# Streaming weights from two planes: 256 rows of 4 KB for 128 rows of 8 KB

### What is the reference?

```python
h = rmsnorm(x, norm_mix_g[l])
proj = h @ w_in[l]
q, kv, nsa_g, u, v, merge_g = jnp.split(proj, split_points, axis=-1)
...
merged = g[:, :, 0] * (o_a @ w_proj_a[l]) + g[:, :, 1] * (o_b @ w_proj_b[l])
x = x + merged @ w_mix_out[l]
...
x = x + mo @ w_mo[l]
hf = rmsnorm(x, norm_ffn_g[l])
gt, up = jnp.split(hf @ w_ffn_in[l], 2, axis=-1)
x = x + (jax.nn.silu(gt) * up) @ w_ffn_out[l]
return rmsnorm(x, norm_final_g)
```

### What does the change do?

In memory a moving granule is no longer 128 rows of 2048 values, but two planes of 128 rows of 1024 values: plane 0 holds each partition's first two pieces, plane 1 its other two. The DMA reads both planes into the same tile; the tile's contents and every other instruction are the same. Stationary granules keep their form.

```diff
-        stream[name] = dram("w_" + name, [blocks, KSTEPS[name], P, 2048])
+        stream[name] = dram("w_" + name, [blocks, KSTEPS[name], 2, P, 1024])
...
-                    sp.dma_start(raw[SLOT[s]][:], stream[name][j, k]).then_inc(landed[SLOT[s]], 16)
+                    if name in KSTEPS:
+                        planes = stream[name][j, k].rearrange("h p n -> p h n")
+                        sp.dma_start(raw[SLOT[s]][:].rearrange("p (h n) -> p h n", h=2), planes).then_inc(landed[SLOT[s]], 16)
+                    else:
+                        sp.dma_start(raw[SLOT[s]][:], stream[name][j, k]).then_inc(landed[SLOT[s]], 16)
...
     def moving(w):
         k, n = w.shape
-        return np.ascontiguousarray(w.reshape(k // 512, 4, P, n // 512, 512).transpose(3, 0, 2, 1, 4)).reshape(n // 512, k // 512, P, 2048)
+        return np.ascontiguousarray(w.reshape(k // 512, 2, 2, P, n // 512, 512).transpose(4, 0, 1, 3, 2, 5)).reshape(n // 512, k // 512, 2, P, 1024)
```

### What does the profiler show before the change?

How to read it: one execution, slowest core, us unless ns; L and a number is a source line. 1 busy time by engine, 2 the same in 40 slices (tenths; PEclk the granted TensorE clock), 3 DMA queues, 4 the chain that set the end, 5 groups by cost and what they waited for, 6 DMA issues and landing times.

```text
span 946.5 us, 9924 instructions; the slowest of 8 cores (933.8 to 946.5 us)
## 1 busy us (share of the span) xinstructions
PE 791.5 (84%) x3884; PEld 625.2 (66%) x3884; DVE 708.5 (75%) x555; ACT 577.6 (61%) x465; POOL 128.0 (14%) x87
## 2 busy tenths in 40 slices
PE   3788999898899999859999999977777677677776
PEld 1467788687688677649888877755555455455554
DVE  4987944246767888779997599977787787777875
ACT  5345444234565875666776589766766666666664
POOL 5960302200000008950000000000000000000000
PEclk9989989899999999979999999999999999999997
DMA  8557655665877995689999899999999999999992
GB/s 269 196 169 248 204 201 217 218 204 198 304 278 265 327 375 198 231 277 341 295 345 353 314 332 343 343 343 331 347 343 334 329 348 343 325 348 344 344 342 113
DMA packets 38782, 273.96 MB, mean 289 GB/s; under 512 B 4432, under 2 KB 4944, under 8 KB 5712
## 3 DMA queue, kind: packets, MB, share of 16 engines
q1 hardware_dynamic: 37440, 271.14, 83.3%
q10 hardware_dynamic: 1296, 2.18, 0.8%
HBM read 272.78 MB, written 0.52 MB: 289 GB/s over the span
## 4 chain that ended last, share of the span: by engine, by line
PE 40%; DMA 35%; DVE 13%; POOL 5%; ACT 5%; issue 2%; SPq 0%; ACTq 0%; POOLq 0%; DVEq 0%
DMA raw<-w_out 11%; DMA raw<-w_gt 10%; DVE lo L907 8%; PE banks L490 7%; DMA raw<-w_up 7%; PE banks L491 7%; PE banks L514 6%; PE banks L516 6%; PE banks L515 6%; ACT hi L735 4%; DMA raw<-w_kv 4%; DVE h_lo L911 3%; PE banks L527 2%; POOL sqm_one L1163 2%; POOL sqm_sum L1166 2%
## 5 line engine op out<-in xcount | busy, mean ns | idle before, releaser
L907 DVE TENSOR_TENSOR lo<-raw,hi 128x2048 fp32r<-128x2048 f32 (+1 forms) x253 | 578.7, 2305 | 159.9 <-ACT hi L735 158.9
L735 ACT ACTIVATE hi<-raw 128x2048 fp32r<-128x2048 f32 (+1 forms) x257 | 473.1, 1853 | 249.7 <-PE banks L516 73.8
L490 PE MATMUL banks<-hi,st_b 128*128 128x512 f32 x416 | 169.7, 408 | 52.5 <-DVE lo L907 36.9
L491 PE MATMUL banks<-lo,st_b 128*128 128x512 f32 x416 | 163.0, 392 | 0.0
L490 PEld LDWEIGHTS banks<-hi,st_b 128*128 128x128 f32 x416 | 78.1, 188 | 89.1 <-issue 69.2
L514 PE MATMUL banks<-h_hi,hi 128*128 128x512 f32 x192 | 80.5, 419 | 32.6 <-DVE h_lo L911 21.2
L490 PE MATMUL banks<-hi,ff_st 128*128 128x512 f32 x176 | 73.1, 415 | 36.7 <-DVE lo L907 21.8
L490 PE MATMUL banks<-hi,st_a 128*128 128x512 f32 x208 | 85.3, 410 | 4.4 <-DVE lo L907 3.9
L491 PEld LDWEIGHTS banks<-lo,st_b 128*128 128x128 f32 x416 | 78.2, 188 | 13.8
L491 PE MATMUL banks<-lo,st_a 128*128 128x512 f32 x208 | 82.4, 396 | 0.0
L515 PE MATMUL banks<-h_lo,hi 128*128 128x512 f32 x192 | 77.7, 405 | 0.0
(11 more groups left out here) (203 smaller groups left out, 905.9 us busy)
## 6 DMA issues: line engine op xcount, KB each, us to landing
raw<-w_gt SPq DMA_DIRECT2D x44, 1024.0 KB, 31.9
raw<-w_up SPq DMA_DIRECT2D x44, 1024.0 KB, 32.6
raw<-w_out SPq DMA_DIRECT2D x44, 1024.0 KB, 33.7
raw<-w_merge SPq DMA_DIRECT2D x32, 1024.0 KB, 8.4
raw<-w_mix SPq DMA_DIRECT2D x16, 1024.0 KB, 11.2
raw<-w_kv SPq DMA_DIRECT2D x12, 1024.0 KB, 7.4
raw<-w_v SPq DMA_DIRECT2D x8, 1024.0 KB, 7.0
raw<-w_q SPq DMA_DIRECT2D x8, 1024.0 KB, 9.0
```

What stands on the lines that cost most here:

```text
L490: pe.matmul(acc((name, j)), st, w_hi[:, 512 * i:512 * i + 512], start=k == 0, stop=False)
L491: mm = pe.matmul(acc((name, j)), st, w_lo[:, 512 * i:512 * i + 512], start=False, stop=k == kn - 1)
L735: act.activation(hi[i % HI_SLOTS][:, part], raw[SLOT[s]][:, part], ACT.Copy).then_inc(hi_done, 1)
L907: dve.tensor_tensor(lo[SLOT[s]][:, part], raw[SLOT[s]][:, part], hi[i % HI_SLOTS][:, part].bitcast(F32), ALU.subtract).then_inc(lo_done, 1)
```

### How fast was the old version?

| | |
|---|---|
| measured time | 946.05 us, median of 3 (943.69 to 958.16) |
| span of the profiled execution, slowest core | 946.5 us (all cores 933.8 to 946.5) |
| TensorE, VectorE, ScalarE, GpSimd busy | 84%, 75%, 61%, 14% |
| bytes moved, packets | 273.96 MB, 38,782 |
| chain that ended last | PE 40%, DMA 35%, DVE 13%, POOL 5%, ACT 5% |
| in it, by line | `w_out` 11%, `w_gt` 10% and `w_up` 7% DMA; VectorE `lo` 8% |
| issue to landing of a `w_gt`, `w_up`, `w_out` granule | 31.9, 32.6, 33.7 us |

### Did it help?

Change in run time: +0.86%.

| | before | after |
|---|---|---|
| measured time, median | 945.82 us | 953.66 us |
| ratio, 95% interval | 1 | 1.0086 [1.0066, 1.0106] |
| span of the profiled execution, slowest core | 946.5 us | 952.9 us |
| packets, bytes | 38,782, 273.96 MB | 67,966, 273.96 MB |
| issue to landing of a `w_gt`, `w_up`, `w_out` granule | 31.9, 32.6, 33.7 us | 22.9, 22.4, 22.9 us |

The kernel became about 8 us slower, a real difference well under 2%.

What follows compares the result with a forecast made beforehand. The prediction took the weight stream to bound the kernel from about 470 to 920 us. The doubled rows' 22 ns would mostly hide in a wait of 60 to 80 ns per 8 KB, leaving a few microseconds: 949 us, range 938 to 978.

Steps and rivals of the forecast that it cites:

- That the stream bounds the kernel from about 470 us on, and that the change costs little before: From about 470 to 920 us the weight stream binds, DMA engines 98 to 100% busy; before, slack or bursts make fetch speed matter little.
- That a row's own cost is some 22 ns: In the DMA queues, a line through 381 ns per 8 KB row and 105 ns per 1.9 KB row leaves about 22 ns.
- That the cost hides in the wait of the rows for something outside the engines: In the saturated stretch, 60 to 80 ns of every 8 KB is waiting, probably for memory; 22 ns more work fits in.
- The bursts of 410 to 437 GB/s: For some 8 us near 350 us, engines held this rate with 8 KB rows, taken to show 340 GB/s is not their limit.
- That the time would be 949 us, 3 more than before: Whole kernel: most of the added row cost hidden, a few microseconds left, 949 us; within 2% had chance 0.62.
- The rival named beside it, that the cost adds to the wait and gives 972 us: Saturated stretch: two rows take 403 ns against 381, 450 us become 476; slower by over 2% had chance 0.30.

### Why the time came out in the range, and which step failed

The main cause of the 8 us: a row costs its DMA engine about 9 ns whatever its length, and this comes on top of the time in which rows wait. Doubling the rows took the median from 309 ns per 8 KB to twice 159 ns, and the mean from 383 to 391 ns. The stream bounds the kernel in its last 118 MB, and these took 370.6 us instead of 364.5, 6.1 us more. That is all of what the profiled executions differ by, 940.2 and 946.3 us as means over their cores; the remaining 2 us or so between the medians of all runs were not traced to a place. Rows of 2 KB, the same cost taken three times instead of once, made the last 118 MB 27 us longer, where 25 to 27 were expected, and layouts that kept rows of 8 KB but moved them in memory stayed within 0.1% of the time before.

- **That the stream bounds the kernel from about 470 us on, and that the change costs little before: the second is right, the first about 90 us too early.** The shares given for it, TensorE at 72 to 77 us of 100, are those from 600 us on; from 470 to 600 us TensorE is busy 124 us of 130. The chain of the kernel before, by line, from 470 to 600 us and from 600 to 900 us:

```profile
by line: DVE lo L907 25.1%; PE banks L490 13.0%; PE banks L491 11.7%; PE banks L514 8.0%; PE banks L515 7.4%; PE banks L516 7.4%; ACT hi L735 6.6%; PE banks L541 4.4%; PE banks L527 4.2%; issue 3.4%; PE banks L704 1.5%; PE banks L722 1.2%;
by line: DMA raw<-w_out 35.1%; DMA raw<-w_gt 33.0%; DMA raw<-w_up 22.6%; DVE lo L907 4.6%; ACT hi L735 4.2%; PE banks L490 3.3%; PE banks L491 2.5%; issue 1.4%; PE banks L527 0.3%; SPq L426 0.1%
```

The first line has no DMA among the largest parts, though the DMA engines were 98% busy there. From the 5th to the 140th MB, which arrives at about 560 us, the stream took 538.3 us before and 538.4 us after, and all of the traced loss lies behind that. So the cost counts over about 365 us and not 450.
- **That a row's own cost is some 22 ns: mis-sized.** A straight line through the mean times of the 8 KB rows of one queue and the 1.9 KB rows of another gave it, and both means hold waits. The medians of the same trace, 84 ns at 2 KB and 309 ns at 8 KB, give 9 ns.
- **That the cost hides in the wait of the rows for something outside the engines: wrong, this is the step that failed.** If it had been so, what the mean time of a row has above the median would have shrunk by the rows' cost. It was 74 ns per 8 KB before and 73 after, 76 with 4 KB rows and a small gap, and 78 with 2 KB rows. With 2 KB rows the mean rose by 31 ns, of which 27 are the rows' own. The bursts of 410 to 437 GB/s were real, and 4 KB rows show them too, but 340 GB/s is not a ceiling with room below it. By these numbers the engines work their rows and wait in turn, so a cost added to each row slows the stream: in the windows from 470 to 900 us, 338 to 340 GB/s before became 328 to 335 after, and 316 to 320 with rows of 2 KB.
- **That the time would be 949 us, 3 more than before: near, by luck.** A cost taken too high, a stretch taken too long and a hiding that did not happen largely cancelled. With the measured terms, 383 to 391 ns over the 365 us in which the stream bounds the kernel, the sum is some 8 us. Between 1 and 2 us of it came back because the engines had fewer gaps: in the stretch read, packets filled 99.5% of the engines' time before and 99.9% after, a mean over the cores. The last 118 MB show the 6.1 us that are left.
- **The rival named beside it, that the cost adds to the wait and gives 972 us, had the mechanism right** and the size too high, by the same 22 ns and the same 450 us.

The Trainium skill says, in "DMA: Bandwidth & Descriptors", section "Where 436 GB/s comes from", that a transfer from HBM to SBUF is bound by the memory's share per core, about 358 GB/s. By that rule alone rows of 4 KB would have left the rate where it was; the traces here have 340 GB/s and show that it falls with shorter rows, so the measurement decides against it as a full account. The same page of the Trainium skill, section "Why small descriptors are slow (HBM only)", names a fixed overhead of about three cycles per packet inside the engine. The kind of cost agrees with the traces; the size that they show is 9 ns for a row. That section of the Trainium skill counts in beats of 32 bytes; 37.5 ns per KB make a beat about 1.2 ns, an estimate, so 9 ns are nearly eight beats and not three, and the measurement decides.

Two rivals were tried and fell. If the distance between the planes had been the cause, 8 KB rows spread 352 KB apart would have been slower, and 4 KB rows without planes as fast as before; the first had a ratio of 0.9991 [0.9974, 1.0007], and two layouts of the second kind were slower than the planes. If the shorter time from issue to landing (33 to 23 us) had been the cause, the kernel before with that time held at 21.5 us would have been slower; it took 364.3 us for its last 118 MB, for 364.5.

What stays open: 4 KB rows cost more in two other layouts, 967.61 us (ratio 1.0218) with a gap of 256 bytes between a partition's two rows and 976.39 us (1.0316) with two granules interleaved, for 953.66 us (1.0086) with the planes, though the median row is 159 ns in all three. So the 9 ns account for the planes and for only a part of the other two, which lost 5.5 and 8.8 us before the 140th MB as well, where the planes lost nothing. The same interleaving with 8 KB rows cost nothing (1.0009). With 4 KB rows interleaved the granted clock from 560 to 900 us was 0.94 to 0.96 over the cores, for 0.98 to 1.00 before; no run tells whether this costs time or follows from the slower stream. Why the planes are the cheapest of the three, and what the rows wait for, was not settled.

### What carries over to other kernels?

Where a stream saturates the DMA engines, count its rows: here each row beyond the needed ones took some 9 ns of one engine, also with rows as long as 4 KB. The gap between the burst rate and the sustained rate was not room in which added work hid; compare the median packet with the mean one, and see whether the difference shrinks when the work grows. Take the price of a row from medians by size, as mean times hold waits: the trace of the kernel before had the 9 ns in it. Count the cost only where the chain shows DMA, not wherever the DMA engines are busy. In the layouts tried the placement in memory was free with 8 KB rows and not with shorter ones.

### What did the runs show of the hardware that was not expected?

The time from issue to landing of a granule fell by a third, from 33 to 23 us, and that alone cost nothing: the kernel before with this time held at 21.5 us had a ratio of 1.0020 [0.9971, 1.0069]. SyncE's issues of `w_out` and of an early weight, `w_v`, bear on it (minimum, median and maximum ns, first and last start in us). From the kernel before:

```profile
L426 SPq DMA_DIRECT2D raw<-w_out x44: 456/2666/8013, 764.8 to 899.6; - x44
L426 SPq DMA_DIRECT2D raw<-w_v x8: 327/328/772, 5.3 to 65.6; - x8
```

from the kernel after:

```profile
L428 SPq DMA_DIRECT2D raw<-w_out x44: 475/2866/7092, 781.2 to 917.8; - x44
L428 SPq DMA_DIRECT2D raw<-w_v x8: 367/368/2956, 5.5 to 64.5; - x8
```

and from the run with 4 KB rows and a gap of 256 bytes:

```profile
L427 SPq DMA_DIRECT2D raw<-w_out x44: 624/2944/7402, 790.7 to 930.2; - x44
L427 SPq DMA_DIRECT2D raw<-w_v x8: 539/540/2603, 5.6 to 64.5; - x8
```

In all three a median issue of `w_out` takes 2.7 to 2.9 us, nearly as long as a granule needs to move at this rate, which points to an issue that is itself held back. With more rows per granule fewer granules were in flight, by estimate about 11 before (33.7 us at 3.09 us each), 7 after (22.9 us at 3.14) and 5 with 2 KB rows (17.6 us at 3.32); what sets the number was not tested. A median `w_v` issue early in the kernel takes 328 ns before, 368 ns for the planes and 540 ns for the gap, the last two both with 256 rows. The two kinds of fetch are thus not handled alike from the issue on, which may bear on the open point above; no run followed it.
